# The last expert's rows and the closing norm: one-hot products in PSUM in place of a scatter to memory and a stage of its own

## The diff under test

The last expert no longer scatters. The eight tiles of x_mid, as the first 15 experts leave them, are loaded into raw buffers during the last expert, with the gain and a row of place numbers. VectorE makes a one-hot matrix of the last expert's tokens (own_row), the scaled outcome is split into two float32r parts, and TensorE multiplies the one with the other for each tile of 128 rows. For tiles 1, 3 and 5 x is first put into the PSUM bank by a product with the identity, and the norm reads PSUM; for tiles 0, 2, 4, 6 and 7 VectorE adds the product to x. The statistics are taken in two groups of four tiles. The norm runs in the experts' block, and the block of its own goes. Cut to its core:

```diff
+        LAST = EXPERTS - 1
+        X_RAW = [(UNITS - RAW + m) % RAW for m in range(NT // 2)]
+        gain_row = raw[(UNITS - RAW + NT // 2) % RAW][:, 0:D]
+        places = raw[(UNITS - RAW + NT // 2) % RAW][:, D:D + P]
+        own_row = part[(UNITS - 4) % PARTS][0][:, 0:SEQ]
+        y_part = [part[(UNITS - 3) % PARTS][k][:, 0:D] for k in range(2)]
+        END_BANKS = ((gate_ps[:, 0, :], gate_ps[:, 1, :]), (up_ps[:, 0, :], up_ps[:, 1, :]),
+                     (turn[0][:].rearrange("p c n -> p (c n)"), turn[1][:].rearrange("p c n -> p (c n)")),
+                     (y_ps[:, 0, :], y_ps[:, 1, :]))
+        END_BANK = (0, 1, 2, 3, 2, 0, 2, 1)
+        IN_PSUM = {1: up_ps, 3: y_ps, 5: gate_ps}
+        SUM_ORDER = (0, 1, 2, 3, 5, 4, 6, 7)
+        ADD_ORDER = (0, 2, 4, 6, 7)
+        SQUARE_ORDER = (1, 0, 3, 2, 5, 4, 6, 7)
+        END_GROUPS = ((0, 4), (4, 8))
+
+        def x_tile(t):
+            return raw[X_RAW[t // 2]][:, (t % 2) * D:(t % 2) * D + D]
...
+            sp.wait_ge(scattered, 16 * LAST)
+            for m in range(NT // 2):
+                sp.wait_ge(w_split, UNITS * LAST + UNITS - RAW + m + 1)
+                sp.dma_start(raw[X_RAW[m]][:].rearrange("p (c n) -> p c n", c=2),
+                             x_mid[2 * m * P:2 * (m + 1) * P, :].rearrange("(c p) n -> p c n", p=P)).then_inc(x_in[m], 16)
+            sp.wait_ge(w_split, UNITS * LAST + UNITS - RAW + NT // 2 + 1)
+            sp.dma_start(places, consts[:, C_ROW:C_ROW + P]).then_inc(gain_in, 16)
+            sp.dma_start(gain_row, norm_final.unsqueeze(0).to_broadcast([P, D])).then_inc(gain_in, 16)
+            for t in range(NT):
+                sp.wait_ge(normed, t + 1)
+                sp.dma_start(out[0, t * P:(t + 1) * P, :], x_tile(t)).then_inc(out_stored, 16)
+            sp.wait_ge(out_stored, 16 * NT)
...
+                if last:
+
+                    return
+                pool.wait_ge(indices_next, e + 2)
+                pool.wait_ge(x_turned, 2 * e + 2)
+                carry_wait(0)
+                gather()
                 pool.wait_ge(indices_now, e + 1)
 
                 pool.wait_ge(y_taken, e + 2)
 
-                pool.wait_ge(carried, 2 * e + (0 if last else 1))
+                pool.wait_ge(carried, 2 * e + 1)
...
                 act.wait_ge(unit_done, PARTS + UNITS * e + UNITS)
+                if last:
+                    for half in range(2):
+                        nc.scalar.activation(y_part[0][:, half * 512:half * 512 + 512], y_ps[:, half, :], ACT.Copy,
+                                             scale=weight[:, LAST:LAST + 1]).then_inc(y_high, 1)
+                    return
 
                 act.wait_ge(y_free, e + 1)
                 act.wait_ge(indices_now, e + 1)
@@ -1831,6 +1883,23 @@
                                      scale=weight_now[:, 0:1]).then_inc(y_taken, 1)
 
             loop(act, body)
+
+            for n, t in enumerate(SQUARE_ORDER):
+                if t in IN_PSUM:
+                    act.wait_ge(row_summed, SUM_ORDER.index(t) + 1)
+                    src = IN_PSUM[t][:]
+                else:
+                    act.wait_ge(x_added, ADD_ORDER.index(t) + 1)
+                    src = x_tile(t).rearrange("p (h n) -> p h n", h=2)
+                if n:
+
+                    act.wait_ge(squared, n)
+                nc.scalar.activation(y_sb[:].rearrange("p (h n) -> p h n", h=2), src, ACT.Square,
+                                     accum_out=stat[:, 0, t:t + 1]).then_inc(squared, 1)
+                for g, (first, end) in enumerate(END_GROUPS):
+                    if n == end - 1:
+                        act.wait_ge(meaned, g + 1)
+                        nc.scalar.activation(stat[:, 1, first:end], stat[:, 3, first:end], ACT.Sqrt).then_inc(rooted, 1)
...
+            dve.wait_ge(unit_done, PARTS + UNITS * LAST + UNITS - 3)
+            dve.wait_ge(gain_in, 32)
+            for t in range(NT):
+                ins = nc.vector.tensor_scalar(own_row[:, t * P:(t + 1) * P], places, float(t * P - 1),
+                                              token_f[:, LAST:LAST + 1], ALU.add, ALU.is_equal)
+            ins.then_inc(rows_ready, 1)
+            for half in range(2):
+                dve.wait_ge(y_high, half + 1)
+                at = slice(half * 512, half * 512 + 512)
+                nc.vector.scalar_tensor_tensor(out=y_part[1][:, at], in0=y_ps[:, half, :], scalar=weight[:, LAST:LAST + 1],
+                                               in1=y_part[0][:, at], op0=ALU.mult, op1=ALU.subtract).then_inc(y_low, 1)
+
+            def add_row(t):
+                dve.wait_ge(x_in[t // 2], 16)
+                dve.wait_ge(row_summed, SUM_ORDER.index(t) + 1)
+                for half in range(2):
+                    at = x_tile(t)[:, half * 512:half * 512 + 512]
+                    ins = nc.vector.tensor_tensor(at, at, END_BANKS[END_BANK[t]][half], ALU.add)
+                ins.then_inc(x_added, 1)
+
+            def root_of_rows(g):
+                first, end = END_GROUPS[g]
+                at = slice(first, end)
+                dve.wait_ge(squared, end)
+                nc.vector.tensor_scalar(stat[:, 3, at], stat[:, 0, at], 1.0 / D, EPS, ALU.mult, ALU.add).then_inc(meaned, 1)
+                dve.wait_ge(rooted, g + 1)
+                inverse_root(nc, chain, stat[:, 2, at], stat[:, 1, at], stat[:, 3, at], stat[:, 4, at])
+                for t in range(first, end):
+                    halves = lambda a: a.rearrange("p (h n) -> p h n", h=2)
+                    src = IN_PSUM[t][:] if t in IN_PSUM else halves(x_tile(t))
+                    nc.vector.scalar_tensor_tensor(out=halves(x_tile(t)), in0=src, scalar=stat[:, 2, t:t + 1],
+                                                   in1=halves(gain_row), op0=ALU.mult, op1=ALU.mult).then_inc(normed, 1)
+
+            for t in ADD_ORDER[0:3]:
+                add_row(t)
+            root_of_rows(0)
+            for t in ADD_ORDER[3:5]:
+                add_row(t)
+            root_of_rows(1)
...
-def normalize_output(nc, sems, x_in, x_mid, norm_final, cst, out):
-
-    with ExitStack() as ctx:
-        sb = lambda n, s, d=F32: ctx.enter_context(nc.sbuf_tensor(f"f_{n}", s, d))
-        sem = lambda n: sems.enter_context(nc.semaphore(f"f_{n}"))
-        x_sb = sb("x", [P, NT, D])
...
+            def put_row(t):
+
+                pe.wait_ge(x_in[t // 2], 16)
+                for half in range(2):
+                    nc.tensor.matmul(END_BANKS[END_BANK[t]][half], ident, x_tile(t)[:, half * 512:half * 512 + 512],
+                                     start=True, stop=False)
+
+            def sum_row(t):
+                for half in range(2):
+                    for k in range(2):
+                        last = nc.tensor.matmul(END_BANKS[END_BANK[t]][half], own_row[:, t * P:(t + 1) * P],
+                                                y_part[k][:, half * 512:half * 512 + 512],
+                                                start=k == 0 and t not in IN_PSUM, stop=k == 1)
+                last.then_inc(row_summed, 1)
+
+            put_row(1)
+            pe.wait_ge(y_low, 2)
+            put_row(3)
+            pe.wait_ge(rows_ready, 1)
+            for t in range(4):
+                sum_row(t)
+            pe.wait_ge(x_added, 1)
+            put_row(5)
+            sum_row(5)
+            pe.wait_ge(x_added, 2)
+            sum_row(4)
+            pe.wait_ge(x_added, 3)
+            sum_row(6)
+            pe.wait_ge(normed, 2)
+            sum_row(7)
```

More of the change, by code:

```diff
@@ L1602, in mixer, with experts @@
     return stored
-def experts(nc, sems, mid_stored, affinity, cst, x_mid, h_mid, w_gate, w_up, w_down):
+def experts(nc, sems, mid_stored, affinity, consts, cst, x_mid, h_mid, w_gate, w_up, w_down, norm_final, out):
     WIDE = (1024, 1024, 768)
@@ L1667, in experts @@
         token_next = sb("token_next", [P, 1], U32)
+        own_token = sb("own_token", [P, 1])
+        stat = sb("stat", [P, 5, NT])
         idle = sb("idle", [P, 2])
@@ L1697, in experts @@
         carried = sem("carried")
+        x_in = [sem(f"x_in{m}") for m in range(NT // 2)]
+        gain_in = sem("gain_in")
+        rows_ready = sem("rows_ready")
+        y_high = sem("y_high")
+        y_low = sem("y_low")
+        row_summed = sem("row_summed")
+        x_added = sem("x_added")
+        squared = sem("squared")
+        meaned = sem("meaned")
+        rooted = sem("rooted")
+        normed = sem("normed")
+        out_stored = sem("out_stored")
         ident = cst[:, C_IDENT:C_IDENT + P]
@@ L1903, in body @@
                     if p == 6:
+                        if last:
+                            continue
                         dve.wait_ge(y_free, e + 1)
[L1906 to L1909, removed]
+                        nc.vector.memset(idle[:, 0:1], 0.0)
+                        nc.vector.tensor_copy(token_next[:], token[:, bass.ds(e + 1, 1)]).then_inc(indices_next, 1)
+                        dve.wait_ge(indices_next, e + 2)
```

(3 more changed lines are left out.)

## What the kernel has to compute

```python
def _expert_choice_moe(h, w_router, w_gate, w_up, w_down):
    ...
    gate, idx = lax.top_k(jnp.swapaxes(affinity, 1, 2), capacity)      # capacity 128
    xg = jax.vmap(lambda hb, ib: hb[ib])(h, idx)
    act = jax.nn.silu(jnp.einsum('becd,edf->becf', xg, w_gate)) * jnp.einsum('becd,edf->becf', xg, w_up)
    y = jnp.einsum('becf,efd->becd', act, w_down) * gate[..., None].astype(h.dtype)
    return jax.vmap(lambda ib, yb: jnp.zeros((s, d), yb.dtype).at[ib.reshape(-1)].add(yb.reshape(-1, d)))(idx, y)

def reference(...):
    ...
    x = x + _expert_choice_moe(_rmsnorm(x, norm_ffn[l]), w_router[l], w_gate[l], w_up[l], w_down[l])
    return _rmsnorm(x, norm_final)     # x: 1024 rows of 1024, float32
```

## Baseline

| | us |
|---|---|
| median of three runs | 2834.0 |
| the profiled execution's own time | 2835.1 |
| its span | 2833.0 |
| TensorE busy | 2718.3 |
| VectorE busy | 1913.1 |
| ScalarE busy | 1613.2 |

### Its profile

The page is one execution under the profiler, slowest core; times in us unless marked ns, Lnnn a source line. Parts: engine busy times, 40 slices in busy tenths (PEclk is TensorE's granted clock), DMA queues, the critical chain, the costliest instruction groups (busy, mean ns, idle before and its releaser), DMA issues. The chain is left out here.

```text
span 2833.0 us, 36844 instructions
## 1 busy us (share of the span) xinstructions
PE 2718.3 (96%) x13534; PEld 2322.0 (82%) x13534; DVE 1913.1 (68%) x1942; ACT 1613.2 (57%) x1475; POOL 216.4 (8%) x232
## 2 busy tenths in 40 slices
PE   7999999999999999957999999999999999999994
PEld 6888887888878888846888888888888888888883
DVE  6523424454554324367888888988898889888985
ACT  6233233343443323325777777777777877787774
POOL 0011010100101111000000000000000000000000
PEclk8999999999999999978999999999999999999997
DMA  4123251521525443357999999999999999999994
GB/s 120 46 97 75 60 99 37 98 75 53 98 48 130 90 104 109 129 215 264 375 384 376 382 384 380 374 388 384 380 376 382 387 372 384 384 384 372 383 375 178
DMA packets 253667, 689.30 MB, mean 243 GB/s; under 512 B 18416, under 2 KB 75888, under 8 KB 253584
## 3 DMA queue, kind: packets, MB, share of 16 engines
q1 hardware_dynamic: 228736, 624.63, 59.2%
q0 software_dynamic: 24848, 63.52, 10.6%
HBM read 633.57 MB, written 54.53 MB: 243 GB/s over the span
## 5 line engine op out<-in xcount | busy, mean ns | idle before, releaser
L1842 DVE TENSOR_TENSOR e_part<-e_raw,e_part 128x2048 fp32r<-128x2048 f32 (+2 forms) x576 | 1196.6, 2110 | 181.1 <-ACT e_part L1792 179.9
L1792 ACT ACTIVATE e_part<-e_raw 128x2048 fp32r<-128x2048 f32 (+2 forms) x576 | 1009.2, 1773 | 313.4 <-PE e_y_ps L1971 171.1
L105 PE MATMUL m_proj<-m_hT,m_w_part 128*128 128x512 f32 (+1 forms) x2352 | 558.0, 395 | 4.9 <-DVE m_hT L864 3.1
L105 PEld LDWEIGHTS m_proj<-m_hT,m_w_part 128*128 128x128 f32 (+1 forms) x2352 | 437.1, 187 | 107.2 <-issue 9.0
L1971 PE MATMUL e_y_ps<-e_part,e_actT 128*128 128x512 f32 x2112 | 497.6, 392 | 0.0
L1991 PE MATMUL e_gate_ps<-e_part,e_xgT 128*128 128x512 f32 (+1 forms) x2304 | 495.7, 373 | 1.5 <-DVE e_xgT L1847 1.5
L1991 PE MATMUL e_up_ps<-e_part,e_xgT 128*128 128x512 f32 (+1 forms) x2304 | 489.0, 371 | 0.0
L1991 PEld LDWEIGHTS e_gate_ps<-e_part,e_xgT 128*128 128x128 f32 x2304 | 422.3, 188 | 62.5 <-issue 1.9
L1991 PEld LDWEIGHTS e_up_ps<-e_part,e_xgT 128*128 128x128 f32 x2304 | 421.7, 188 | 59.8
L1971 PEld LDWEIGHTS e_y_ps<-e_part,e_actT 128*128 128x128 f32 x2112 | 392.8, 188 | 79.2
L844 DVE TENSOR_TENSOR m_w_part<-m_w_raw,m_w_part 128x1024 fp32r<-128x1024 f32 (+1 forms) x93 | 112.2, 1211 | 146.7 <-ACT m_w_part L517 146.7
(11 more groups left out here) (247 smaller groups left out, 1835.5 us busy)
## 6 DMA issues: line engine op xcount, KB each, us to landing
e_raw<-in_w_down_dram SPq DMA_DIRECT2D x160, 1024.0 KB, 7.7
e_raw<-in_w_gate_dram SPq DMA_DIRECT2D x128, 1024.0 KB, 7.5
e_raw<-in_w_up_dram SPq DMA_DIRECT2D x128, 1024.0 KB, 8.7
e_raw<-in_w_gate_dram SPq DMA_DIRECT2D x64, 768.0 KB, 8.8
e_raw<-in_w_up_dram SPq DMA_DIRECT2D x64, 768.0 KB, 5.8
m_w_raw<-in_w_in_dram SPq DMA_DIRECT2D x64, 512.0 KB, 4.7
ret_sum<-m_stage POOLq DMA_DIRECT2D x64, 256.0 KB, 4.9
gla_sum<-m_stage POOLq DMA_DIRECT2D x64, 256.0 KB, 4.8
```

The source lines that it names most:

```text
L105: last = nc.tensor.matmul(out, x_at(x[xi], kc), w_at(w[wi], kc), start=start and kc == 0 and (xi, wi) == (0, 0), stop=stop and kc == chunk ...
L1792: nc.scalar.activation(part[k % PARTS][0][:, 0:size(k)], raw[k % RAW][:, 0:size(k)], ACT.Copy).then_inc(w_high, 1)
L1842: nc.vector.tensor_tensor(part[k % PARTS][1][:, 0:size(k)], raw[k % RAW][:, 0:size(k)], part[k % PARTS][0][:, 0:size(k)], ALU.subtract).th ...
```

## Measured

Run time stayed within half a per cent, down by 0.31%.

| | before | after |
|---|---|---|
| median, us | 2835.4 (10 runs) | 2827.0 (10 runs) |
| lowest to highest, us | 2833.8 to 2838.2 | 2824.7 to 2828.2 |
| the profiled execution's own time, us | 2835.1 | 2827.1 |
| its span, us | 2833.0 | 2825.2 |
| last eviction starts, us from the span's start | 2792.43 | 2792.90 |

The ratio of the times is 0.9969, with a 95% interval of 0.9960 to 0.9979. Before has ten runs here, where the opening figure came from three, so its median is a little higher. It is read from one profiled execution of each kernel.

What follows compares the result with a forecast made beforehand. TensorE was taken to set the pace until the last expert's final product. From 2792.4, halving, products, additions, two statistics chains, norms and stores led to 2826.5 in place of 2833.0; forecast time 2827.2 us, range 2825.0 to 2830.2.

Steps and rivals of the forecast that it cites:

- The chain of work that the forecast names: After the last eviction: halving the outcome, tile 3's put, products, VectorE's additions, two statistics chains, norms, stores; span 2826.5 us.
- TensorE sets the pace until the final product, and loading x and gain under the last expert costs nothing: Last expert: 60 products of 512 columns take 13.89 us, weights asked for long before; x and gain loads add nothing.
- Putting tile 3 into PSUM takes two float32 products of 3.5 / 4 us each, 1.75 us: After the last eviction, before tile 3's four products (0.93 us): loading x into PSUM takes 1.75 us.
- Tiles 0 to 3 summed by 2800.6, tile 5 by 2803.3, tile 4 by 2804.2: TensorE's products after the last eviction: times by which these tiles hold their sums, at 0.93 us per tile's four products.
- Addition, roots and four norms until 2812.4, two additions of 2.6 us, 3 us to the next norm, four norms until 2823.3: VectorE's closing work: tile 4 added 1.3 us, roots 1.5, norms 1.28 each; last square, mean and root 3 us.
- The stores end 3 us later or a little more: Kernel's end: stores finish 3 us or slightly more after the last norm, giving 2826.5 in place of 2833.0.
- The clock falls to half before the new products, giving 2835: Rival after the experts: halved TensorE clock doubles the products, delays the first group about 8 us; no separate chance given.
- What goes: the 11.0 us from eviction to reload, the reload and the chains: After the last eviction: 11.0 us to reload, the reload and per-tile statistics chains vanish; products, additions and two chains come.

## Looking back

### Why the prediction was right, and what its sum had wrong

The kernel went from 2835.4 to 2827.0 us, ratio 0.9969 (0.9960 to 0.9979); forecast were 2827.2 us, in a range of 2825.0 to 2830.2. The chain of work that the forecast names is the one that the trace shows; that the time came out within 0.2 us of it is in part luck, as the points below show.

**The main cause.** From the last expert's eviction to the end the kernel took 40.6 us before and 32.3 after. Taken in steps, each run as a kernel of its own: moving the norm into the experts' block, with the gain loaded early and the scatter kept, gives 37.7; taking the statistics in two groups of four then gives 33.8; replacing scatter and reload by the one-hot product, with x loaded early, gives 32.3. So in this order 6.8 of the 8.3 us come from the block's end that goes (2.9 us; from the scatter's issue to the first load 6.3 us in place of 9.1) and from the eight small chains that become two (3.9 us); the product brings 1.5. These are traces of one execution each. The medians of the same kernels split the gain as 3.1, 2.7 and 2.6 us, so the product's share lies near a fifth or a third, and is not known more closely. What a part brings depends on the order: the product and the early loads with the statistics tile by tile took 42.6 us, 2.0 more than before, and the groups alone, with the norm still in a block of its own and the gain loaded late, 38.8.

**Where the product's head start went.** The first square starts 6.05 us after the eviction, against 11.7 us with the scatter kept. By the first norm that is 14.2 against 19.4 us, by the second group's mean only 22.7 against 24.2: VectorE has to add tiles 6 and 7 and wait for the last square in between. With these two additions left out (and with them the last expert's part of those rows), the second mean follows the fourth norm at once, and the stretch fell by 3.7 us to 28.6.

**Point by point.**

- *TensorE sets the pace until the final product, and loading x and gain under the last expert costs nothing.* It held: the last 60 products took 13.90 us against 13.89, though the busy share of the DMA engines in the 30 us up to 2792 rose from 0.27 to 0.72. It is also needed: with x loaded after the last product the stretch was 39.8 us.
- *Putting tile 3 into PSUM takes two float32 products of 3.5 / 4 us each, 1.75 us.* The price held by luck. The line at the program's start from which it was read, shown here with its start, counts four records, but they come from two products in the kernel's text:

```profile
4.79 3.53 PE L1345 MATMUL m_proj<-m_diag,m_ones 128*128 128x512 f32 x4 [4.79 <-DVE m_diag L1106]
```

So two products took 3.5 us there, about as long as the two products that put tile 1 into PSUM in the kernel that loads x late (3.78 us, at a granted clock of 0.50), although the profile lists 1.00 for that stretch. In the changed kernel, at a granted clock of 1.00, two such products took about 1.7 us. Counting twice as many products as there were made up for a price at about half the speed.
- *Tiles 0 to 3 summed by 2800.6, tile 5 by 2803.3, tile 4 by 2804.2.* The trace has 2800.7, 2803.4 and 2804.3, with an eviction that started 0.5 us later than before.
- *Addition, roots and four norms until 2812.4, two additions of 2.6 us, 3 us to the next norm, four norms until 2823.3.* It was 2811.9, 2.4, 2.7 and 2821.9. The terms were a little too large: four passes of 1.28 us follow each other at 1.20 us and took 4.87 us together, not 5.1. The steps of the sum are also larger than its terms: added up as listed, the terms give a span of 2825.4 us, 1.1 less than the 2826.5 that it states.
- *The stores end 3 us later or a little more.* 3.3 us. The span was forecast at 2826.5 and was 2825.2; the forecast time lay closer only because time and span differ by 1.9 us here (2.1 before), of which it allowed 0.7. A span 1.3 us too long and an allowance 1.2 us too short nearly cancel: that is luck.
- *The clock falls to half before the new products, giving 2835.* It did not: the granted clock was 1.00 until 2806. In the kernel before, the 0.89 of the 6 us after the eviction was a mean, with 1.00 from 2793 to 2796, and the new products start at 2795.1. With x loaded only after the last product TensorE waited 5 us, the clock fell to 0.50, and putting tile 1 into PSUM was busy for 3.78 us in place of 1.88.
- *What goes: the 11.0 us from eviction to reload, the reload and the chains.* All three do go, but the list does not weigh them. The path through memory is its largest figure, while in the order above the runs give most of the gain to the end of the block and the grouping, as the additions take back most of what the shorter path saves. The end of the block, about 2.8 us of the 11.0, was not named as a part of its own.

The saving was forecast at 6.8 us from the opening median of 2834.0, and measured at 8.4 from the wider set of runs.

### What to carry to other kernels

A short path to the first result is worth only what the engine behind it doesn't give back: here the product started the first square 5.7 us earlier and kept 1.5 us, since it handed VectorE additions in the very stretch where VectorE set the end. When a change has several parts, build each sum for the order in which the parts meet; the same product cost 4.9 us with statistics tile by tile and gained 1.5 with groups. Look first for what costs nothing to move: here a block's end (2.9 us), and a constant's load that stood between two loads that matter. And check a price against the kernel's text and the clock of its rows: one product can leave two records.

### What the runs showed of the hardware

The end of one block and the start of the next took 2.6 to 2.8 us between a scatter's issue and the first load that followed (9.1 us with it, 6.3 and 6.5 in the two kernels without). With the gain row, 512 KB once broadcast to 128 partitions, queued between two loads of x, the second square started 3.6 us after the first; in the kernel with the gain loaded earlier and the norm in the experts' block it was 1.3 us.

The load of ScalarE's table for the root took 1.28 us. With the scatter kept and groups of four it began after the fourth square, and the root waited for it, 1.0 us past the mean; in the changed kernel it ran from 2803.78 to 2805.06, while tile 4 was still being summed and added, and the root started right behind its mean. The Trainium skill, "ScalarE: Activation LUTs", section "What ACT_TABLE_LOAD costs", gives about 1.28 us for the load, which this trace shows, and a drain of about 1.38 us beside it. No such drain stands here: with the scatter kept and groups of four the load begins within 0.02 us of the fourth square's last instruction, and the root starts 1.30 us after the load began; so the measured 1.3 us decides.

TensorE's granted clock was 1.00 through the evictions and sums of the changed kernel, and 0.50 after the 5 us wait for x in the kernel that loads it late; it was back at 1.00 in the stretch from 2804.5. These are the two levels, 2.4 and 1.2 GHz, that the Trainium skill names in "TensorE: Matmul & The Clock Gate", "Part 1: The HAM clock gate", for a busy and an idle array. The traces agree in the granted share, 1.00 where TensorE was busy and 0.50 behind the wait.

A put of 128 x 1024 in plain float32 (two products of 512 columns) took about 1.7 us at a granted clock of 1.00, and four float32r products of 512 columns 0.93 (13.90 us for 60). The put's time is a difference: 2.65 us from tile 3's last product to tile 5's, less the four products.
